# Value projections of three mixers by seven block products in place of eight

**Trace summary.** One profiled execution on the slowest core, in us unless ns is written; L12 is line 12 of the kernel. 1 busy time (PEld: TensorE's weight loads), 2 busy tenths in 40 slices (PEclk: granted clock), 3 DMA queues, 4 the chain that ended last, 5 costly groups with the idle time before them and its releaser, 6 DMA issues.

```text
span 1566.9 us, 19531 instructions
## 1 busy us (share of the span) xinstructions
PE 1300.1 (83%) x8577; PEld 731.2 (47%) x8577; DVE 374.2 (24%) x831; ACT 220.6 (14%) x454; POOL 136.7 (9%) x142
## 2 busy tenths in 40 slices
PE   9999887567667679999896657767769999999998
PEld 7454533223223235755543223223234865888853
DVE  1147211001001002466411001001003016222274
ACT  1122100000000001451200000000001023221110
POOL 0104000000000001264100000000001006000000
PEclk9999999888788899999998898888899999999999
DMA  9927799999999999724799999999999960544000
GB/s 345 388 84 278 316 427 427 427 427 427 427 427 427 426 420 369 298 107 188 294 429 427 427 427 427 427 426 427 427 428 386 365 214 24 161 161 161 28 0 27
DMA packets 88276, 498.76 MB, mean 318 GB/s; under 512 B 8452, under 2 KB 31392, under 8 KB 63872
## 3 DMA queue, kind: packets, MB, share of 16 engines
q1 hardware_dynamic: 85728, 490.23, 77.2%
q0 software_dynamic: 2464, 7.29, 1.4%
HBM read 496.42 MB, written 1.07 MB: 318 GB/s over the span
## 4 chain that ended last, share of the span: by engine, by line
PE 52%; DMA 39%; DVE 5%; another core or an unknown queue 2%; ACT 1%; issue 1%; SPq 0%; DVEq 0%; POOL 0%; ACTq 0%
DMA weight_ring<-in_moe_w_down 29%; PE bank L1305 10%; PE bank L831 6%; PE bank L1148 5%; PE bank L848 5%; PE bank L1341 4%; PE bank L1213 4%; PE bank L1200 4%; PE bank L865 3%; DMA weight_ring<-in_moe_w_up 3%; DMA phase_room<-in_moe_w_gate 3%; DMA weight_ring<-in_moe_w_gate 3%; PE bank L836 3%; PE bank L1123 1%
## 5 line engine op out<-in xcount | busy, mean ns | idle before, releaser
L1148 PE MATMUL bank<-weight_ring,x_tok 128*32 128x256 f32 x3328 | 223.5, 416 | 114.6 <-DMA weight_ring<-in_moe_w_up 92.4
L1148 PEld LDWEIGHTS bank<-weight_ring,x_tok 128*32 128x32 f32 x3328 | 109.5, 117 | 224.5 <-issue 81.8
L1200 PE MATMUL bank<-weight_ring,xT 128*32 128x512 f32 x864 | 134.1, 750 | 73.6 <-DMA weight_ring<-in_moe_w_down 68.1
L1305 PE MATMUL bank<-xT,weight_ring 128*128 128x256 f32 (+1 forms) x768 | 153.1, 362 | 0.3 <-ACT xT L1382 0.3
L1305 PEld LDWEIGHTS bank<-xT,weight_ring 128*128 128x128 f32 x768 | 136.0, 190 | 17.1 <-issue 0.6
L2055 DVE TENSOR_TENSOR xT<-xT,bank 128x256 f32<-128x256 f32 x32 | 13.5, 421 | 460.5 <-PE bank L1148 460.5
L1213 PE MATMUL bank<-x_tok,xT 128*128 128x512 f32 x256 | 121.8, 619 | 0.0
L831 PE MATMUL bank<-xT,weight_ring 128*128 128x256 f32 x448 | 97.6, 379 | 0.7 <-ACT phase_room L1413 0.7
L1200 PEld LDWEIGHTS bank<-weight_ring,xT 128*32 128x32 f32 x864 | 27.0, 123 | 151.6 <-DMA weight_ring<-in_moe_w_down 70.8
L848 PE MATMUL bank<-weight_ring,xT 128*128 128x512 f32 x192 | 90.7, 614 | 1.8 <-DVE norm_rows L1961 0.8
L831 PEld LDWEIGHTS bank<-xT,weight_ring 128*128 128x128 f32 x448 | 85.0, 190 | 13.8 <-ACT phase_room L1413 1.5
(11 more groups left out here) (282 smaller groups left out, 1278.3 us busy)
## 6 DMA issues: line engine op xcount, KB each, us to landing
weight_ring<-in_moe_w_gate SPq DMA_DIRECT2D x52, 2048.0 KB, 49.4
weight_ring<-in_moe_w_up SPq DMA_DIRECT2D x52, 2048.0 KB, 49.7
weight_ring<-in_moe_w_down SPq DMA_DIRECT2D x52, 2048.0 KB, 49.0
phase_room<-in_moe_w_gate SPq DMA_DIRECT2D x12, 2048.0 KB, 47.4
phase_room<-in_moe_w_up SPq DMA_DIRECT2D x12, 2048.0 KB, 50.1
weight_ring<-in_w_up SPq DMA_DIRECT2D x22, 1024.0 KB, 8.8
phase_room<-in_moe_w_down SPq DMA_DIRECT2D x8, 2048.0 KB, 50.2
weight_ring<-in_gla_w_in SPq DMA_DIRECT2D x6, 2048.0 KB, 23.3
```

Of the source, the lines that this page charges most:

```text
L1148: last = mm(bank[q * CAP:(q + 1) * CAP, 0:S], xinT[:, 4 * r + k, j * CAP:(j + 1) * CAP], w[k][:, q * S:(q + 1) * S], start=(r == 0 and k = ...
L1200: last = mm(PS[i][k * CAP:(k + 1) * CAP, :], hidT[:, 4 * r + k, :], w[k][:, i * 512:(i + 1) * 512], start=(r == 0), stop=(r == 1), skip_gr ...
L1305: last = mm(PS[bank_pair + c // 2][:, at + tokens.start:at + tokens.stop], w[:, k, c * P:(c + 1) * P], xT[:, k, tokens], start=(k == 0), s ...
```

**Starting point.**

| what | value |
|---|---|
| time, median of 3 runs | 1566.83 us (1565.08 to 1568.69) |
| profiled execution, its own time | 1568.65 us |
| its span, first to last instruction | 1566.9 us |
| mean granted TensorE clock | 0.933 of full speed |
| TensorE matmuls busy | 1300.1 us (83%) |
| VectorE, ScalarE, GpSimd busy | 374.2, 220.6, 136.7 us (24%, 14%, 9%) |
| mean DMA rate over the span | 318 GB/s |
| share of the chain that ended last: TensorE, DMA, VectorE | 52%, 39%, 5% |
| of it: waits for `in_moe_w_down` | 29% |
| DMA rate in the slices of the expert stages | mostly 427 GB/s |

**Reference program.**

```python
def mlstm_mixer(x, w_in, gate_b, norm_g, w_out):
    qk = ML_HEADS * ML_DK
    z = x @ w_in
    q, k, v, o, gates = jnp.split(z, [qk, 2 * qk, 2 * qk + D_MODEL, 2 * qk + 2 * D_MODEL], axis=-1)
...
    h = head_norm(h_fwd + h_bwd, norm_g).astype(x.dtype)
    return (jax.nn.sigmoid(o) * h) @ w_out

def gla_mixer(x, w_in, gate_w, gate_b, norm_g, w_out):
...
    z = x @ w_in
    q, k, v, r, glr = jnp.split(z, [qk, 2 * qk, 2 * qk + D_MODEL, 2 * qk + 2 * D_MODEL], axis=-1)
...
    return (jax.nn.silu(r) * o) @ w_out

        qkv = (y @ w_qkv[i]).reshape(B, S, 3, N_HEADS, HEAD_DIM)
        q = qkv[:, :, 0].transpose(0, 2, 1, 3)
        k = qkv[:, :, 1].transpose(0, 2, 1, 3)
        v = qkv[:, :, 2].transpose(0, 2, 1, 3)
```

**Modification.** All three value projections take the seven block products. The helpers of the output projections are made general: `block_product` and `block_project` serve six projections (values and outputs of the three mixers), and the products' sums are written by `take_value` into the value buffers. Both value tiles are loaded first in each mixer. In mLSTM the value products come first, the first tile's weights landing in four groups of rows and the second tile's in two; gates go between products 5 and 7, and queries and keys behind product 4. In GLA the seven products stand ahead of queries and keys, with the gate work between products 2 and 3 and between 5 and 7; only the output gate's four pieces are left to fill the level loop (26 of their 32 products in its 16 steps). GpSimd makes the weight sums of a value projection ahead of its other work in each mixer.

```diff
-    T_OUT = (T_MLSTM + 6, T_GLA + 6, T_WO)
+
+    V_MLSTM, O_MLSTM, V_GLA, O_GLA, V_ATT, O_ATT = range(6)
+    T_BLOCK = (T_MLSTM, T_MLSTM + 6, T_GLA, T_GLA + 6, T_QKV, T_WO)
     HALF = KC // 2
+
+    BLOCK_BANKS = [{1: b, 2: b + 1, 3: b + 2, 6: b, 5: b + 3, 7: b, 4: b + 1} for b in (0, 4, 0, 4, 4, 4)]
+
+    sums_room = {V_GLA: gb_t[:, :], V_ATT: room[:, 6144:6144 + 2048]}
...
-    def tokens_sum(x):
-        return acc_t[:, 512 * (x - 1):512 * x].rearrange("p (k s) -> p k s", s=P)
+    def tokens_sum(u, x):
+        r = sums_room[u] if u in sums_room else acc_t[:, :]
+        return r[:, 512 * (x - 1):512 * x].rearrange("p (k s) -> p k s", s=P)
...
     def weight_block(u, second, columns):
-        w = slot(T_OUT[u] + 1 - columns).rearrange("p (k n) -> p k n", k=KC)
+        w = slot(T_BLOCK[u] + (1 - columns if u % 2 else columns)).rearrange("p (k n) -> p k n", k=KC)
...
+        value_tiles = [slot(T_MLSTM + j).rearrange("p (k n) -> p k n", k=KC) for j in range(2)]
         for i in range(4):
             ks = slice(2 * i, 2 * i + 2)
-            last = sp.dma_start(slot(0).rearrange("p (k n) -> p k n", k=KC)[:, ks], w_in[:, ks, 0:512]
-                                ).then_inc(first_rows_landed[i], 16)
-
-        sp.sem_inc(landed[0], 16)
-        columns(T_MLSTM + 1, t["mlstm_w_in"][0], 512, 1)
+            sp.dma_start(value_tiles[0][:, ks], w_in[:, ks, 1024:1536]).then_inc(first_rows_landed[i], 16)
+        for half in (1, 0):
+            ks = slice(4 * half, 4 * half + 4)
+            sp.dma_start(value_tiles[1][:, ks], w_in[:, ks, 1536:2048]).then_inc(second_rows_landed[half], 16)
+
+        for j in range(2):
+            sp.sem_inc(landed[SLOT_OF[T_MLSTM + j]], 16)
+        columns(T_MLSTM + 2, t["mlstm_w_in"][0], 0, 1)
         sp.wait_ge(gates_zero, 1)
         sp.dma_start(wgate, w_in[:, :, 3072:3088]).then_inc(small_landed[0], 16)
         sp.dma_start(gate_bias[0:16], t["mlstm_gate_b"][0].rearrange("a b (c o) -> (a b c) o", o=1)
                      ).then_inc(small_landed[0], 16)
+        sp.dma_start(consts[:, P:], t["const_main"][:, P:]).then_inc(const_landed, 16)
+        columns(T_MLSTM + 3, t["mlstm_w_in"][0], 512, 1)
         sp.dma_start(rel_T, t["rel_bias_2"].rearrange("h b -> b h"), allow_slow_non_contiguous=True
                      ).then_inc(small_landed[1], 16)
         sp.dma_start(dist_hot, t["const_onehot"]).then_inc(small_landed[1], 16)
-        sp.dma_start(consts[:, P:], t["const_main"][:, P:]).then_inc(const_landed, 16)
-        columns(T_MLSTM + 2, t["mlstm_w_in"][0], 1024, 4)
+        columns(T_MLSTM + 4, t["mlstm_w_in"][0], 2048, 2)
...
-        columns(T_GLA, t["gla_w_in"][0], 2 * H * DK, 1)
-        columns(T_GLA + 1, t["gla_w_in"][0], 0, 2)
-        columns(T_GLA + 3, t["gla_w_in"][0], 2 * H * DK + 512, 3)
-        out_columns(T_OUT[1], t["gla_w_out"][0])
+        columns(T_GLA, t["gla_w_in"][0], 2 * H * DK, 2)
+        columns(T_GLA + 2, t["gla_w_in"][0], 0, 2)
+        columns(T_GLA + 4, t["gla_w_in"][0], 2 * H * DK + H * DV, 2)
...
-        columns(T_QKV, t["w_qkv_2"][0], 2 * D, 1)
-        columns(T_QKV + 1, t["w_qkv_2"][0], 0, 4)
-        columns(T_QKV + 5, t["w_qkv_2"][0], 2 * D + 512, 1)
-        out_columns(T_OUT[2], t["w_o_2"][0])
+        columns(T_QKV, t["w_qkv_2"][0], 2 * D, 2)
+        columns(T_QKV + 2, t["w_qkv_2"][0], 0, 4)
...
         def first_weight_sums(u):
-            for j in range(2):
-                arrived(pool, T_OUT[u] + j)
+            if u == V_MLSTM:
+                for s in (*first_rows_landed[0:2], second_rows_landed[0]):
+                    pool.wait_ge(s, 16)
+            else:
+                for j in range(2):
+                    arrived(pool, T_BLOCK[u] + j)
             for k in range(HALF):
                 a, b = weight_block(u, 0, 1)[:, k], weight_block(u, 0, 0)[:, k]
                 nc.gpsimd.tensor_tensor(a, a, b, ALU.subtract).then_inc(weights_summed[1], 1)
...
-        first_weight_sums(0)
+        first_weight_sums(V_MLSTM)
+        last_weight_sums(V_MLSTM)
+        pool.wait_ge(small_landed[2], 16)
+        nc.gpsimd.tensor_copy(level_masks[:, :], masks_f32).then_inc(masks_ready, 1)
+        pool.wait_ge(relb_copied, 1)
+        pool.wait_ge(ones_ready, 3)
+        pool.dma_start(bias_dram.ap(), bias_rows).then_inc(relb_stored, 16)
+        first_weight_sums(O_MLSTM)
         for part in range(3):
             output_gate(0, part)
         pool.wait_ge(weights_done, H)
         norm_rows(t["ln_g"][0, 0], t["ln_b"][0, 0])
-        last_weight_sums(0)
...
+        first_weight_sums(V_GLA)
+        last_weight_sums(V_GLA)
         pool.wait_ge(b_ready, 1)
...
+        first_weight_sums(V_ATT)
+        last_weight_sums(V_ATT)
         pool.wait_ge(tokens_ready, tokens_count(U_ATT, TT - 1))
...
+        def block_product(u, x):
+
+            left, second, columns = {
+                1: (tokens_block(0, 0), 0, 0), 2: (tokens_block(0, 1), 1, 0), 3: (tokens_sum(u, 4), 1, 1),
+                6: (tokens_sum(u, 2), 1, 1), 5: (tokens_sum(u, 1), 0, 1), 7: (tokens_sum(u, 3), 0, 0),
+                4: (tokens_block(1, 1), 1, 0)}[x]
+            made = {4: 4, 5: 1, 6: 2, 7: 3}
+            w = weight_block(u, second, columns)
+            if u == V_MLSTM and x == 3:
+                pe.wait_ge(second_rows_landed[1], 16)
+            elif u > V_MLSTM and x in (1, 2, 3):
+                arrived(pe, T_BLOCK[u] + (1 - columns if u % 2 else columns))
+            if x == 3:
+                pe.wait_ge(blocks_summed, 4 * u + 3)
+            elif x == 6:
+
+                pe.wait_ge(out_taken, 9 * u + 1)
+            elif x == 7:
+                pe.wait_ge(blocks_summed, 4 * u + 4)
+                pe.wait_ge(out_taken, 9 * u + 4)
+            for k in range(HALF):
+                if u == V_MLSTM and x in (1, 2) and k % 2 == 0:
+                    pe.wait_ge(first_rows_landed[2 * (x - 1) + k // 2], 16)
+                if x in made:
+                    pe.wait_ge(weights_summed[made[x]], HALF * u + k + 1)
+                last = mm(PS[BLOCK_BANKS[u][x]][:, :], left[:, k], w[:, k], start=(x not in (6, 7) and k == 0),
+                          stop=(k == HALF - 1), skip_group_check=True)
+                if x == 3 or k == HALF - 1:
+                    if x == 4:
+                        last.then_inc(tile_used, 1 if u % 2 else 2)
+                    else:
+                        last.then_inc(tile_used if x == 5 and u % 2 else out_done, 1)
+
+        def block_project(u, use=None, src=acc):
             if use is not None:
-                turn_only(acc, use, 0)
-            for j in range(2):
-                arrived(pe, T_OUT[u] + j)
+                turn_only(src, use, 0)
+                arrived(pe, T_BLOCK[u])
+                turned_bank(use, 0)
+            block_product(u, 1)
             if use is not None:
-                turned_bank(use, 0)
-            product(1, tokens_block(0, 0), 0, 0, 4)
-            if use is not None:
-                turn_only(acc, use, 1)
+                turn_only(src, use, 1)
                 turned_bank(use, 1)
-            product(2, tokens_block(0, 1), 1, 0, 5)
-            pe.wait_ge(blocks_summed, 4 * u + 3)
-            product(3, tokens_sum(4), 1, 1, 6)
-
-            pe.wait_ge(out_taken, 9 * u + 1)
-            product(6, tokens_sum(2), 1, 1, 4, first=False)
-            product(5, tokens_sum(1), 0, 1, 7)
-            pe.wait_ge(blocks_summed, 4 * u + 4)
-            pe.wait_ge(out_taken, 9 * u + 4)
-            product(7, tokens_sum(3), 0, 0, 4, first=False)
+            for x in (2, 3, 6, 5, 7):
+                block_product(u, x)
             if use is not None:
                 turned_bank(use, 3)
-            product(4, tokens_block(1, 1), 1, 0, 5)
+            block_product(u, 4)
...
         def mlstm():
             pe.wait_ge(zeros_ready, 1)
             keep_busy(3, PS[4], xT_t[:, 0:P], xT_t[:, 0:S])
-            transposes(x_tok, U_X0)
-            keep_busy(3, PS[4], ident, ident)
-            for b in range(2 * TT):
-                turned_bank(U_X0, b)
-
-            w = slot(T_MLSTM).rearrange("p (k n) -> p k n", k=KC)
-            for i in range(4):
-                pe.wait_ge(first_rows_landed[i], 16)
-                for c in range(4):
-                    for k in (2 * i, 2 * i + 1):
-                        last = mm(PS[c][:, 0:S], w[:, k, c * P:(c + 1) * P], xT[:, k, :],
-                                  start=(k == 0), stop=(k == KC - 1))
-            last.then_inc(tile_used, 1)
-
-            pe.wait_ge(small_landed[1], 32)
-            mm(PS[7][0:AH, 0:S], rel_T, dist_hot, start=True, stop=True).then_inc(relb_done, 1)
+            turn_only(x_tok, U_X0, 0)
+            keep_busy(2, PS[4], ident, ident)
+            turned_bank(U_X0, 0)
+            block_product(V_MLSTM, 1)
+            turn_only(x_tok, U_X0, 1)
+            turned_bank(U_X0, 1)
+            for x in (2, 3, 6, 5):
+                block_product(V_MLSTM, x)
...
```

(213 more changed lines are left out.)

203 lines of the change are left out of this document (96 added, 107 removed).

**After the run.** Run time stayed within half a per cent, down by 0.16%.

The changed kernel takes 1563.1 us (median of 20 runs, 1561.2 to 1566.45) where the kernel before takes 1565.33 us (median of 20 on the same chips, 1563.58 to 1568.82). The ratio is 0.9984, with a 95% interval of 0.9977 to 0.9992: 2.5 us faster, 1.3 to 3.6. The forecast was 1557.0 us, about 10 us faster, with a range of 1552.5 to 1563.

A forecast was written before the change was run, and what follows sets the result against it. TensorE was taken to pace the three mixers, with expert stages waiting on a weight stream behind them. Gains of 4 us in mLSTM, 4.5 in GLA and 1.5 in attention sum to 10 us: 1557.0 us, range 1552.5 to 1563.

The forecast's parts named there:

- mLSTM 4: mLSTM mixer: products saved, less idle on weight sums, plus gate-chain gaps now hidden, taken as a 4 us gain.
- GLA 4.5: GLA mixer: value products removed, a shorter level loop, earlier GpSimd differences and vanished small stalls, 4.5 us gained.
- attention 1.5: Attention mixer: only one product before the second token tile, so 2 us of idle and 1.5 us gained.
- 3.5 us of products saved: Each value projection: 4 of 32 products at 0.865 us removed, 3.5 us each, 10.4 us in all.
- 2 to 3 us of idle on the weight sums: mLSTM's start: second weight tile near 18.5 us, sixth-numbered product near 21, so TensorE idles 2 to 3 us.
- small gaps of the gate chain that vanish: mLSTM: small TensorE gaps from the gate chain, now hidden behind 28 us of queries and keys; no separate size.
- stalls that vanish: GLA: small stalls said to vanish too, within its 4.5 us gain; no separate size.
- The 16 steps of its level loop: GLA's level loop: each step shrinks from 3.0 to 2.3 us, still above VectorE's 2.0 us.
- idle ahead of the second token tile: Attention's start: TensorE has only one product before the second token tile and idles 2 us.
- a mixer's gain moves the end one to one: All mixers: one that ends earlier moves everything behind it, expert stages and their weight stream included, by as much.

The follow-up runs named there:

- the second trace: The changed kernel run again with no edit, for a second profile and more times: 1563.0 us, ratio 0.9977 to the kernel before.

**Why the prediction was wrong.**

**The main cause: mLSTM did not give the 4 us that were forecast for it; by the traces it lost 2.6 us.** The kernel was forecast 10 us faster (mLSTM 4, GLA 4.5, attention 1.5) and became 2.5 us faster by the ratio, 1.3 to 3.6. In traces with mLSTM in its old order the first routing product behind it starts at 157.6, 153.4 and 155.0 us, and at 155.3 when the 5.2 us left out in a fourth are put back; with the new order it starts at 156.9 and 159.0. The means, 155.31 and 157.95, make a loss of 2.6 us, half of it ahead of the first product of mLSTM's heads and half from there on. With mLSTM put back as it was and the other two changed the kernel took 1559.32 us against 1564.68 of the kernel before, ratio 0.9970 (0.9961 to 0.9979); the full change made 0.9984 (0.9977 to 0.9992) in one comparison and 0.9977 (0.9965 to 0.9989) in another. Had mLSTM given 4 us, the kernel with it put back would have come to a ratio near 1.000, and the interval ends at 0.9979. That mLSTM lost, and how much, rests on the traces, four against two, which differ among themselves by up to 4.2 us.

**The step that failed is the sum for mLSTM**: 3.5 us of products saved, less 2 to 3 us of idle on the weight sums, plus small gaps of the gate chain that vanish, taken as 4 us. For that the gaps had to give 2.5 to 3.5 us. Three things were different.

First, the start. The change puts the one projection that needs arithmetic on its weights into the first 27 us of the program, where nothing lies between a weight's landing and its use. GpSimd began its sums at 18.79 us, when the last part of the second tile had landed, and the chain of GpSimd's four sums (6.0 us) and VectorE's behind them ended at 27.1 us. TensorE was through with all that needed none of the later sums at 23.2 us and had only 1.7 us of work to put in between, which leaves 2.1 us idle; with these sums left out the heads started 2.7 us earlier. That much idle time was forecast. The whole loss at the start was larger: from the first value product at 9.27 us to the last late sum at 27.06 us TensorE had 13.9 us of work (15 of the 28 products and the turn of the second token tile), so 3.9 us were lost, and 6.1 us in the second trace, where 2 to 3 were booked.

Second, the clock. TensorE waited 2.6 us for its first weights after the first token tile had been turned, and came back at a granted clock of 0.50, the 1.2 GHz level; the first product took 5.4 us in one trace and 6.6 in the other, where four products of 0.865 us take 3.5. The Trainium skill (TensorE: Matmul & The Clock Gate, "What's actually happening") puts it so: "the default state is throttled, and activity releases the throttle". The trace with idle products in that gap agrees: the clock stayed at 1.00 and the product took 3.67 us. Against the first trace this bought only 0.2 us at the heads, as the chain of weight sums ended no earlier; against the second, in which the slow product had held up the second token tile and so VectorE's sums (begun at 23.61 us in place of 20.40), it was 2.3 us. The old order is not free of this: in two of its four traces the first projection of queries ran partly at the half clock, and took 14.8 us in place of 14.05; in a third it took 15.5 us at full clock.

Third, the gate chain, which was said to be hidden behind 28 us of queries and keys. Its small gaps on TensorE in the kernel before are these:

```profile
28.12 1.89 PE L927 MATMUL bank<-phase_room,consts 128*4 128x256 f32 x8 [0.59 <-ACT phase_room L1461]
...
73.16 1.10 PE L956 MATMUL bank<-norm_rows,consts 4*128 4x256 f32 x4 [0.89 <-DVE phase_room L1705]
```

They are 1.5 us together, where the sum needed 2.5 to 3.5, and only the first vanished. The gate rows were ready early (47 us), but their columns are turned only behind the keys, and ScalarE first drains the keys' bank and then loads a table ahead of the exponential. In the old order 27.7 us of value products stood behind that turn and covered it; the change moved them ahead. The changed kernel's timeline shows what TensorE waits for:

```profile
69.99 0.41 PE L968 MATMUL bank<-consts,norm_rows 4*128 4x4 f32 x4
70.10 0.60 ACT L1417 ACTIVATE phase_room<-bank 128x512 f32<-128x512 f32 x1 [13.63 <-PE bank L857]
...
70.68 0.18 ACT L1471 ACTIVATE small<-bank 128x16 f32<-128x16 f32 x1
70.87 1.28 ACT L1472 ACT_TABLE_LOAD   x1
72.17 0.18 ACT L1472 ACTIVATE small<-bank 128x16 f32<-128x16 f32 x1
72.45 1.12 PE L982 MATMUL bank<-norm_rows,consts 4*128 4x256 f32 x4 [1.80 <-ACTq L1473]
```

1.80 us of idle, 0.9 us more than the old order had there: the gaps took 0.3 us in place of giving some 3. The Trainium skill (ScalarE: Activation LUTs, "What ACT_TABLE_LOAD costs") states about 1283 ns for such a load, which the 1.28 us here match. The longer gap was followed by a half-clock stretch in the first head in all three traces that had it unfilled, worth 1.7 us in two of them and 3.4 us in the third. The old order, with its gap of 0.89 us, had one in one trace of four. With the gap filled, in one trace, the first head ran at full clock. On the means this stretch cost the new order 1.3 us more than the old.

Together: 3.5 us of products, less 5.0 us at the start (the mean of 3.9 and 6.1) where the old order lost 0.7, less 0.3 us of gaps, less 1.3 us in the first head, is a loss of 2.4 us, against 2.6 between the means.

**One trace read as typical.** The kernel before's 73.16 us at the heads, its half-clock stretch of 1.7 us in the first head and another in GLA's first product were chance: a second trace of the same kernel had none of them and was 5.2 us shorter, while the medians of the two comparisons agree (1566.51 and 1566.66 us). The same chance made the first pair of traces differ by 7.3 us where the medians differ by 2.2. How much of this the forecast had booked as stalls that vanish is not known, as it gave them no sizes.

**What was right.** GLA: forecast 4.5 us. From its first transpose to the routing it takes 156.1, 154.4 and (with 5.2 us put back) 154.5 us in its old form, and 150.6 to 151.1 in five traces of the new one: 4.2 us on the means, 3.6 us without the 156.1, which holds a half-clock stretch. The products saved are 3.5 us of it, so the stalls that were to vanish there are hardly to be seen. The 16 steps of its level loop shrank from 3.05 to 2.36 us, where 3.0 to 2.3 was forecast, and VectorE and GpSimd kept up. Attention: forecast 1.5 us. The gain from its first transpose to its output projection is 1.8 us on the means of the traces, with 1.84 us of idle ahead of the second token tile where 2 us were forecast. The claim that a mixer's gain moves the end one to one is right as well: with 10.4 us of products left out in mLSTM and GLA the kernel before was 11.1 us faster (9.2 to 13.2), and the expert stages took 441.0 to 445.5 us in every trace. Together, 4.2 + 1.8 - 2.6 = 3.4 us, which lies in the measured 1.3 to 3.6.

**The range.** It ended at 1563, 2.3 us under the kernel before, and the changed kernel came to 1563.1. The range left no room for a mixer that loses. That the time came so close to its edge says nothing for the forecast, of whose 10 us a quarter came.

**What to carry to other kernels.**

Fewer multiplications for more additions pay where the operands lie ready before TensorE asks for them; at the head of a program, where weights are used as they land, each addition stands in the path. Plain products first with the summed ones behind them is the order to try there; it was not run here with seven products. Before a stage's small gaps are booked as a gain, add them up in the timeline, see them in a second trace of the same kernel, and look at what the new order leaves uncovered. And a wait of one or two microseconds on TensorE is to be priced with the half-clock stretch that may follow it, which behind the wait of 1.8 us cost about as much again in two traces and twice as much in a third.

**What the runs showed of the hardware.**

VectorE's sums slow down when GpSimd makes sums at the same time. The two groups of the changed kernel, by form, on VectorE in mLSTM (with GpSimd at work throughout) and on VectorE in attention (where GpSimd's first sums were over, and its last ones ran beside three of the four), columns: line, engine, operation, tiles, shapes, count, busy us, mean ns, idle before:

```profile
L1756 DVE TENSOR_TENSOR weight_ring<-weight_ring 128x512 f32<-128x512 f32 x4 | 6.6, 1710 | 0.0
```

```profile
L1756 DVE TENSOR_TENSOR weight_ring<-weight_ring 128x512 f32<-128x512 f32 x4 | 4.6, 1212 | 0.0
```

A sum of the same size on token blocks, with GpSimd idle, took 0.69 us in both places (in the second trace two of these fell beside GpSimd's sums in mLSTM, and took 1.64 and 1.75 us), and GpSimd's own went from 1.27 us alone to 1.53 us. The Trainium skill (SBUF — State Buffer, "SBUF: two separate sides") states that the port pair that VectorE and GpSimd share "is an exclusive lock, not a bandwidth split". The traces agree in the main: side by side the sums came in pairs every 1.67 us (VectorE's released TensorE at 23.72, 25.39 and 27.06 us), more than GpSimd's 1.27 us alone and not far from the 1.96 us of one behind the other. What the sums would take in mLSTM without that was not tried by itself.
